# The low half of the split weights computed by GpSimd instead of VectorE, and VectorE's eight blocks as a loop

## The chip, the cores and the metric

One Trainium2 chip, one core. The number that counts is the device time of one launch in microseconds (us), the median of several runs. TensorE multiplies, VectorE (DVE in the rows), ScalarE (ACT) and GpSimd (POOL) do elementwise work, SyncE (SP) only issues transfers from HBM. All five run their own instruction streams and meet at semaphores.

## The reference

One layer for 256 prompt tokens and 64 decode tokens (320 in all), width 1024, all in float32:

```
proj = x @ w_in + b_in                     # 1024 -> 7 * 1024
xa, ga, b_gate, c_gate, v_sc, m_a, m_b = split(proj, 7)
h    = rglru(causal_dwconv(xa) + bias, ...)  # gates from 64x64 blocks, then a scan over time
y_a  = h * gelu(ga)
y_b  = b_gate * causal_dwconv(c_gate * v_sc)
mixed = (sigmoid(m_a) * y_a + sigmoid(m_b) * y_b) @ w_out
x    = layernorm(2 ** 0.25 * x + mixed)
x    = layernorm(2 ** 0.25 * x + moe(x))     # top 4 of 32 experts, clamped SwiGLU
```

## The kernel before

The kernel has three stages. The projection stage takes some 223 us, the output projection, layer norm and routing some 60, and the experts, two to a loop iteration, the rest.

**Projection.** `w_in` is cut into 56 pieces of 1024 x 128 weights, `NP = 7 * KC`. Piece q belongs to channel block c = q // 7 (128 channels) and to kind j = q % 7, in the order XA, CG, V, GA, BG, MA, MB. To get float32 accuracy from TensorE's faster fp32r form, each piece is split in two: `w_hi` is the piece rounded to fp32r, and `w_lo = raw - w_hi`. TensorE then adds three products for each piece (w_hi with x_hi, w_hi with x_lo, w_lo with x_hi; line 591, 24 matmuls a piece). `raw`, `w_hi` and `w_lo` are rings of `RING = 4` pieces.

For each piece the engines do this:

- SyncE loads `raw` (line 292) when `lo_ok` says that the subtraction four pieces earlier is done.
- ScalarE rounds it to `w_hi` (`split_high`, line 428). It runs three pieces ahead: before it takes the result of piece q it has split piece q + 3. For each piece it also moves the result out of PSUM with bias or function (lines 456 to 466).
- VectorE subtracts (`split_low`, line 801) and counts `lo_ok`.
- TensorE waits for `lo_ok`, then runs the 24 matmuls.

**The block on VectorE.** Besides the subtractions, VectorE has for each block a chain of some 45 instructions, almost each of which waits for the one before it (`link`). The *head* (lines 861 to 889) is two short convolutions, on the results XA, CG and V. The *tail* (lines 894 to 916) comes after the last piece of the block, the two gate matmuls (line 599) and ScalarE's functions `t_ok` and `sq_ok`: a reciprocal (903), the scan (912) and the mix, which counts `block_ok`. Since the buffer of CG is also the head's result, ScalarE doesn't take piece CG of block c + 1 before `block_ok` of block c (line 460), and it issues its instructions in order: the later `split_high` wait behind this one.

Before, the order is written out in Python: `for c in range(KC)`, with the subtractions of pieces 7c+4 to 7c+10 placed by hand inside block c (`ahead(4)` after line 864, `ahead(5)` after 878, `ahead(6)` to `ahead(9)` after 889, `ahead(10)` after 901).

**GpSimd** writes constants during the first 4 us (lines 398 to 410) and then has nothing to do until the final layer norm, where it does the multiply and the add of two token tiles (lines 416 and 418) while VectorE works on the statistics of the next tile.

**After the projection**, SyncE loads `w_out` in four parts over the rings `raw` and `w_hi` (line 329): part 0 when 54 subtractions are done, part 1 after 56, parts 2 and 3 when 54 and 56 pieces are multiplied. TensorE's output projection is line 609.

Of the kernel before, what the change touches and what calls it, by code (L numbers as in the profile page):

```python
# [15 lines left out]
KC = D // P  # L16
# [5 lines left out]
NP = 7 * KC  # L22
RING = 4
PB = 4
# [18 lines left out]
ALU = mybir.AluOpType  # L43
ACT = mybir.ActivationFunctionType
AX_X = mybir.AxisListType.X
F32 = mybir.dt.float32
# [10 lines left out]
LAST_SUMS = ((1, 6), (0, 4), (2, 0))  # L57
T_ORDER = (2, 0, 1)
XT_BANK = {2: 5, 0: 0, 1: 2}
K_PAIR = 4  # L60


class Chain:
# [11 lines left out]
def hybrid_layer(nc, x_prompt, x_sample, state_h, state_conv, state_sc, w_in, b_in, conv_a_w,  # L75
# [5 lines left out]
    with ctx:  # L81
# [17 lines left out]
        def place(name, shape, offset, dt=F32):  # L99
            return nc.alloc_sbuf_tensor_at(name, shape, dt, offset=base + offset)  # L100
# [31 lines left out]
        raw = place("raw", [P, RING, KC, P], DN)  # L132
        w_hi = place("w_hi", [P, RING, KC, P], DN + 2 * slot, F32R)
        w_lo = place("w_lo", [P, RING, KC, P], DN + 4 * slot, F32R)
# [107 lines left out]
        hi_ok, lo_ok = sem("hi_ok"), sem("lo_ok")  # L242
# [153 lines left out]
        @block.gpsimd  # L396
        def _(pool):
            pool.memset(ident[:, :], 0.0).then_inc(pool_own, 1)
            pool.memset(upper[:, :], 1.0).then_inc(pool_own, 1)
            pool.memset(ones[:, :], 1.0).then_inc(const_ok, 1)  # L400
            pool.wait_ge(pool_own, 2)
            pool.affine_select(out=ident[:, :], in_=ident[:, :], compare_op=ALU.not_equal, fill=1.0,
                               base=0, pattern=[[-1, P]], channel_multiplier=1).then_inc(const_ok, 1)

            pool.affine_select(out=upper[:, :], in_=upper[:, :], compare_op=ALU.is_gt, fill=0.0,
                               base=0, pattern=[[1, P]], channel_multiplier=-1).then_inc(const_ok, 1)
            pool.memset(wab, 0.0).then_inc(zero_ok, 1)
            pool.iota(iota[:, :], pattern=[[1, (NB + 1) * ROWS]], base=0, channel_multiplier=0,
                      allow_small_or_imprecise_dtypes=True).then_inc(const_ok, 1)
            pool.iota(row_no[:, :], pattern=[[0, 1]], base=0, channel_multiplier=1,  # L410
                      allow_small_or_imprecise_dtypes=True).then_inc(const_ok, 1)

            for q, (t, _) in enumerate(LAST_SUMS[:2]):
                n = TILES[t][1]
                pool.wait_ge(scaled_ok, q + 1)
                pool.tensor_tensor(x1[0:n, t, :], x1[0:n, t, :], ln2g[0:n, :], ALU.mult).then_inc(pool_own, 1)
                pool.wait_ge(pool_own, q + 3)
                pool.tensor_tensor(x1[0:n, t, :], x1[0:n, t, :], ln2b[0:n, :], ALU.add).then_inc(out_ok, 1)
# [373 lines left out]
        def _(dve):  # L792
            link = Chain(dve, dve_own)

            dve.memset(xa_p[:, 0:3], 0.0).then_inc(xa_free, 1)
            link(dve.memset(cv_p[:, 0:2], 0.0))

            def split_low(q):

                dve.wait_ge(hi_ok, q + 1)  # L800
                dve.tensor_tensor(w_lo[:, q % RING], raw[:, q % RING], w_hi[:, q % RING].bitcast(F32),  # L801
                                  ALU.subtract).then_inc(lo_ok, 1)

            split_low(0)
            for k in range(KC):
                dve.wait_ge(proj_taken, k + 1)
                dve.tensor_tensor(x_lo[:, k, :], PS[:, k % 6, 0:T], x_hi[:, k, :].bitcast(F32), ALU.subtract)\
                   .then_inc(xlo_ok, 1)
            split_low(1)
            dve.wait_ge(gates_taken, 1)  # L810
            dve.tensor_scalar(bhalf, prm[:, BIN + MA * KC:BIN + (MA + 2) * KC], 0.5, None, ALU.mult)
            dve.tensor_scalar(ghalf, prm[:, LBA:LBA + 2 * KC], 0.5, None, ALU.mult)
# [1 line left out]
            ez, ab, s1, q = (spt[:, k, :] for k in range(4))  # L814
# [2 lines left out]


            link(dve.tensor_scalar(sp2, q, 0.0, None, ALU.max))
            split_low(2)  # L820
            dve.wait_ge(prm_ok, 2)
            link(dve.tensor_scalar(s1, ez, 2.0, None, ALU.add))
            link(dve.reciprocal(q, s1))
# [15 lines left out]
                return dve.scalar_tensor_tensor(out=out, in0=in0, scalar=scalar, in1=in1, op0=op0, op1=op1)  # L839

            dve.wait_ge(wab_in, 64)
            split_low(3)
            for c in range(KC):
                def ahead(j):
                    if 7 * c + j < NP:
                        split_low(7 * c + j)

                def taken(j):
                    dve.wait_ge(proj_taken, c * 7 + (KC + j))

                def state(lo, n):
                    return stT[:, ds(c, 1), lo:lo + n].rearrange("p a r -> p (a r)")

                def rows_of(lo, n):
                    return so[:, ds(c, 1), lo:lo + n].rearrange("p a r -> p (a r)")

                def by_seq(ap, j):
                    return ap.rearrange("p (b j) -> p b j", j=j)


                dve.tensor_copy(wcur[:, :, :], wab[:, :, ds(c, 1), :].rearrange("p a c n -> p (a c) n"))\
                   .then_inc(wcur_ok, 1)

                link(dve.tensor_copy(xa_s[:, :, 0:3], by_seq(state(8, 24), 3)))
                ahead(4)
                taken(1)
                dve.tensor_scalar(pr(xc), xa_p[:, 0:SEQ], par(CAW, c), par(CAB, c), ALU.mult, ALU.add)
                link(dve.tensor_scalar(sm(xc), xa_s[:, :, 0:DS], par(CAW, c), par(CAB, c), ALU.mult, ALU.add))
                for j in range(1, 4):
                    stt(pr(xc), xa_p[:, j:j + SEQ], par(CAW + 8 * j, c), pr(xc), ALU.mult, ALU.add)  # L870
                    last = stt(sm(xc), xa_s[:, :, j:j + DS], par(CAW + 8 * j, c), sm(xc), ALU.mult, ALU.add)
                    if j < 3:
                        link(last)
                last.then_inc(xc_ok, 1)
                dve.tensor_copy(rows_of(9, 3), xa_p[:, SEQ:SEQ + 3])
                dve.tensor_copy(by_seq(rows_of(12, 24), 3), xa_s[:, :, DS:DS + 3]).then_inc(xa_free, 1)

                dve.tensor_copy(cv_s[:, :, 0:2], by_seq(state(32, 16), 2))
                ahead(5)
                taken(3)  # L880
                dve.tensor_tensor(cv_p[:, 2:2 + SEQ], pr(cgt), pr(vt), ALU.mult)
                link(dve.tensor_tensor(cv_s[:, :, 2:2 + DS], sm(cgt), sm(vt), ALU.mult))
                dve.tensor_scalar(pr(uc), cv_p[:, 0:SEQ], par(CBW, c), None, ALU.mult)
                link(dve.tensor_scalar(sm(uc), cv_s[:, :, 0:DS], par(CBW, c), None, ALU.mult))
                for j in range(1, 3):
                    stt(pr(uc), cv_p[:, j:j + SEQ], par(CBW + 8 * j, c), pr(uc), ALU.mult, ALU.add)
                    link(stt(sm(uc), cv_s[:, :, j:j + DS], par(CBW + 8 * j, c), sm(uc), ALU.mult, ALU.add))
                dve.tensor_copy(rows_of(36, 2), cv_p[:, SEQ:SEQ + 2])
                link(dve.tensor_copy(by_seq(rows_of(38, 16), 2), cv_s[:, :, DS:DS + 2]))

                for j in range(6, 10):
                    ahead(j)
                taken(7)
                link(stt(tmb, tmb, 1.0, bgt, ALU.add, ALU.mult))
                link(dve.tensor_tensor(tmb, tmb, uc, ALU.mult))
                link(stt(tma, tma, 1.0, gel, ALU.add, ALU.mult))

                dve.wait_ge(t_ok, c + 1)
                dve.wait_ge(xc_ok, c + 1)
                stt(ti, ti, 1.0, xc, ALU.add, ALU.mult)  # L900
                link(dve.tensor_scalar(aa, tr, 1.0, None, ALU.add))
                ahead(10)
                link(dve.reciprocal(rr, aa))  # L903
                dve.wait_ge(sq_ok, c + 1)
                dve.tensor_scalar(aa, rr, 2.0, -1.0, ALU.mult, ALU.add)
                link(dve.tensor_tensor(sq, sq, rr, ALU.mult))
                link(dve.tensor_tensor(ti, ti, sq, ALU.mult))

                link(dve.tensor_tensor(small[:, :], sm(aa)[:, :, 0], state(0, 8), ALU.mult))
                dve.memset(sm(aa)[:, :, 0], 0.0)  # L910
                link(dve.tensor_tensor(sm(ti)[:, :, 0], sm(ti)[:, :, 0], small[:, :], ALU.add))
                link(dve.tensor_tensor_scan(hh, aa, ti, 0.0, ALU.mult, ALU.add))
                dve.tensor_copy(rows_of(0, 1), hh[:, SEQ - 1:SEQ])
                dve.tensor_copy(rows_of(1, 8), sm(hh)[:, :, DS - 1])
                link(dve.tensor_tensor(tma, tma, hh, ALU.mult))
                dve.tensor_tensor(mixT[:, ds(c, 1), :].rearrange("p a t -> p (a t)"), tma, tmb, ALU.add)\
                   .then_inc(block_ok, 1)

            def statistics(t, n, src, h):

# [139 lines left out]
            def one_pair(p):  # L1060
                start, off = link.n, link.off
                link.off = p * K_PAIR + off
                for s in range(2):
# [17 lines left out]
                    weigh(e, b)  # L1081
                assert link.n - start == K_PAIR, link.n - start
                link.n = start
# [15 lines left out]
            link = Chain(dve, dve_end)  # L1099
# [37 lines left out]
```

## Time and profile before

| | |
|---|---|
| median of 3 runs | 1289.51 us (1287.65 to 1291.01) |
| profiled execution | 1289.51 us, span of its instructions 1287.7 us |
| TensorE busy | 1267.0 us, 98% of the span |
| VectorE busy | 481.9 us, 37% (21.1 of each 26.15 us of the projection stage) |
| ScalarE busy | 246.7 us |
| GpSimd busy | 12.8 us, 16 instructions |
| granted TensorE clock | 0.992 of full speed on average |

A row of the profile gives start and duration in us, engine, source line, operation, tile written <- tiles read, the shape, and in brackets how long the engine had been idle before it and what ended the idle time. PEld is TensorE's weight load.

### The profile page before, as it was taken

What the parts mean: (1) busy time and instruction counts of PE and PEld (TensorE: products, weight loads), DVE (VectorE), ACT (ScalarE), POOL (GpSimd) and SP (SyncE); (2) the same over time, 40 slices, a digit from 0 to 9 for tenths busy, and PEclk for the clock granted to TensorE, in tenths of its full rate; (3) what the DMA queues carried; (4) which work ended last, traced back from release to release, by engine and by line L of the source; (5) the groups of instructions that cost most, each with busy time, mean ns of one, the idle gap of its engine ahead of it and who ended that gap; (6) DMA issues with size and microseconds to landing.
All of it is one profiled execution on the core that took longest, in us unless ns stands there. A gap on an engine that the chain in (4) does not pass through costs nothing.

```text
span 1287.7 us, 16768 instructions
## 1 busy us (share of the span) xinstructions
PE 1267.0 (98%) x6213; PEld 569.9 (44%) x6213; DVE 481.9 (37%) x990; ACT 246.7 (19%) x391; POOL 12.8 (1%) x16
## 2 busy tenths in 40 slices
PE   9999999999999999999999999999999999999995
PEld 8999999363333333333333333333333333333331
DVE  6778887662222222222222223222222222222225
ACT  5555554021111111111111110111111111111111
POOL 1000000000000000000000000000000000000002
PEclk9999999999999999999999998999999999999998
DMA  9676445466899999999999998999999999999951
GB/s 253 197 228 214 147 139 194 170 248 278 348 404 416 414 416 414 418 411 418 411 417 413 416 411 322 415 406 417 415 417 416 412 415 414 414 413 417 418 210 41
DMA packets 136118, 442.82 MB, mean 344 GB/s; under 512 B 10728, under 2 KB 68216, under 8 KB 103294
## 3 DMA queue, kind: packets, MB, share of 16 engines
q1 hardware_dynamic: 135998, 442.29, 87.7%
q8 instruction: 13, 0.21, 0.1%
q10 hardware_dynamic: 96, 0.22, 0.0%
q14 instruction: 11, 0.09, 0.0%
HBM read 440.95 MB, written 1.53 MB: 344 GB/s over the span
## 4 chain that ended last, share of the span: by engine, by line
PE 85%; DVE 10%; issue 2%; ACT 2%; DMA 1%; POOL 0%; DVEq 0%; ACTq 0%; POOLq 0%
PE PS L730 35%; PE PS L760 17%; PE PS L693 8%; PE PS L680 7%; PE PS L723 4%; PE PS L591 4%; PE PS L686 3%; PE PS L609 2%; DVE w_lo L801 2%; DVE tiles L839 2%; PE PS L741 1%; DVE tiles L903 1%; PE PS L558 1%; PE PS L599 1%; DMA ring_dn<-in_w_out 1%
## 5 line engine op out<-in xcount | busy, mean ns | idle before, releaser
L730 PE MATMUL PS<-ring_gu,mid 128*64 128x512 f32 x1920 | 420.4, 595 | 0.0
L730 PEld LDWEIGHTS PS<-ring_gu,mid 128*64 128x64 f32 x1920 | 135.3, 137 | 283.7 <-issue 283.7
L1071 DVE TENSOR_SCALAR mid<-PS 128x512 f32<-128x512 f32 x32 | 22.1, 692 | 620.6 <-PE PS L730 620.6
L760 PE MATMUL PS<-ring_dn,mid 128*64 128x512 f32 x1024 | 226.8, 595 | 0.0
L1051 DVE TENSOR_TENSOR x_tok<-x_tok,PS 128x1024 f32<-128x1024 f32 (+1 forms) x96 | 117.0, 1218 | 73.2 <-PE PS L693 73.2
L591 PE MATMUL PS<-x_hi,w_hi 128*128 128x320 f32 x448 | 140.9, 315 | 1.3 <-DVE w_lo L801 1.3
L591 PE MATMUL PS<-x_hi,w_lo 128*128 128x320 f32 x448 | 138.4, 309 | 0.0
L591 PE MATMUL PS<-x_lo,w_hi 128*128 128x320 f32 x448 | 138.4, 309 | 0.0
L760 PEld LDWEIGHTS PS<-ring_dn,mid 128*64 128x64 f32 x1024 | 70.3, 137 | 152.5 <-issue 128.3
L530 ACT ACTIVATE mid<-mid 128x512 f32<-128x512 f32 x32 | 20.2, 630 | 516.5 <-DVE mid L1071 516.5
L693 PE MATMUL PS<-mid,gt_sb 64*128 64x512 f32 (+1 forms) x384 | 106.7, 632 | 0.0
L680 PE MATMUL PS<-x,mid 128*64 128x512 f32 (+1 forms) x396 | 95.5, 600 | 0.0
L591 PEld LDWEIGHTS PS<-x_hi,w_hi 128*128 128x128 f32 x448 | 84.1, 188 | 3.7 <-issue 3.1
L591 PEld LDWEIGHTS PS<-x_lo,w_hi 128*128 128x128 f32 x448 | 84.1, 188 | 0.6
L591 PEld LDWEIGHTS PS<-x_hi,w_lo 128*128 128x128 f32 x448 | 84.1, 188 | 0.0
L801 DVE TENSOR_TENSOR w_lo<-raw,w_hi 128x1024 fp32r<-128x1024 f32 x56 | 66.8, 1222 | 23.4 <-ACT w_hi L428 22.8
L538 ACT ACTIVATE mid<-PS 128x512 f32<-128x512 f32 x32 | 19.1, 597 | 239.7 <-PE PS L760 239.7
L723 PE MATMUL PS<-brow,mid 32*64 32x512 f32 x256 | 63.6, 615 | 0.2 <-ACT mid L521 0.2
L428 ACT ACTIVATE w_hi<-raw 128x1024 fp32r<-128x1024 f32 x56 | 59.0, 1053 | 7.5 <-DVE dsm L831 4.1
L680 PEld LDWEIGHTS PS<-x,mid 128*64 128x64 f32 (+1 forms) x396 | 25.3, 135 | 64.0 <-issue 63.9
L686 PEld LDWEIGHTS PS<-ident,mid 128*128 128x128 f32 x260 | 27.3, 140 | 50.3 <-ACT gt_sb L533 26.0
L839 DVE SCALAR_TENSOR_TENSOR mid<-mid 128x512 f32<-128x512 f32 x64 | 44.3, 692 | 6.5 <-ACT mid L530 5.4
(193 smaller groups left out, 733.0 us busy)
## 6 DMA issues: line engine op xcount, KB each, us to landing
ring_gu<-in_w_gu SPq DMA_DIRECT2D x240, 1024.0 KB, 8.4
ring_dn<-in_w_down SPq DMA_DIRECT2D x128, 1024.0 KB, 17.0
raw<-in_w_in SPq DMA_DIRECT2D x56, 512.0 KB, 5.1
ring_last<-in_w_gu SPq DMA_DIRECT2D x16, 1024.0 KB, 12.6
ring_dn<-in_w_out SPq DMA_DIRECT2D x4, 1024.0 KB, 5.9
x_tok<-in_x_prompt SPq DMA_DIRECT2D x1, 1024.0 KB, 6.5
out<-x SPq DMA_DIRECT2D x2, 512.0 KB, 2.6
ring_dn<-in_ln_g SPq DMA_DIRECT2D x1, 512.0 KB, 4.7
```

Source lines behind the costliest of these rows:

```text
L428: act.activation(w_hi[:, q % RING], raw[:, q % RING], ACT.Copy).then_inc(hi_ok, 1)
L591: last = mm(PS[:, j % 6, 0:T], w[:, q % RING, k, :], x[:, k, :], start=(k == 0 and n == 0), stop=(k == KC - 1 and n == 2))
L609: last = mm(out, mixT[:, k, t0:t0 + n], slot_out[:, k // 2, k % 2, a * HALF:(a + 1) * HALF], start=(k == 0), stop=(k == KC - 1))
L680: last = mm(PS[64 * a:64 * a + 64, XB, :], onehot[0:n, t, :], x1[0:n, t, a * HALF:(a + 1) * HALF], start=(t == 0), stop=(t == 2))
L686: last = pe.transpose(PS[:, TB, j * P:(j + 1) * P], src[:, j * P:(j + 1) * P], ident[:, :])
L693: last = mm(PS[0:n, CB[t] + a, :], gt_sb[64 * a:64 * a + 64, par, t0:t0 + n], y_sb[64 * a:64 * a + 64, :], start=True, stop=True)
L723: mm(PS[64 * a:64 * a + 64, b, :], esel[:, s, :], bgu[:, (2 * b + a) * HALF:(2 * b + a + 1) * HALF], start=True, stop=False)
L730: last = mm(PS[64 * a:64 * a + 64, b, :], xgT[:, k % 4, k // 4, :], gu_tile(s, k)[:, (2 * b + a) * HALF:(2 * b + a + 1) * HALF], start=Fal ...
L760: last = mm(PS[64 * a:64 * a + 64, XB, :], hT[:, k % 4, k // 4, :], ring_dn[:, u, o:o + HALF], start=(k == 0), stop=(k == KC - 1))
L801: dve.tensor_tensor(w_lo[:, q % RING], raw[:, q % RING], w_hi[:, q % RING].bitcast(F32), ALU.subtract).then_inc(lo_ok, 1)
L839: return dve.scalar_tensor_tensor(out=out, in0=in0, scalar=scalar, in1=in1, op0=op0, op1=op1)
L1051: dve.tensor_tensor(halves(y_acc[0:n, t, :]), halves(y_acc[0:n, t, :]), PS[0:n, bank:bank + 2, :], ALU.add).then_inc(c_taken, 1)
```

## The change

The 56 subtractions move from VectorE's stream to GpSimd's, as a loop of two iterations with 28 instructions each, behind the constants. VectorE keeps its chain, and its eight blocks become one `Fori` loop over c, so that the parameters, states and output rows of a block, and the semaphore values it waits for, are now addressed by a register. Nothing else moves: rings, loads, ScalarE's and TensorE's order are as before.

```
+            with pool.Fori(0, KC // PB) as g:
+                for q in range(7 * PB):
+                    pool.wait_ge(hi_ok, g * (7 * PB) + (q + 1))
+                    pool.tensor_tensor(w_lo[:, q % RING], raw[:, q % RING], w_hi[:, q % RING].bitcast(F32),
+                                       ALU.subtract).then_inc(lo_ok, 1)
...
-            def split_low(q):
-
-                dve.wait_ge(hi_ok, q + 1)
-                dve.tensor_tensor(w_lo[:, q % RING], raw[:, q % RING], w_hi[:, q % RING].bitcast(F32),
-                                  ALU.subtract).then_inc(lo_ok, 1)
-
-            split_low(0)
...
-            split_low(1)
...
-            split_low(2)
...
-            split_low(3)
-            for c in range(KC):
-                def ahead(j):
-                    if 7 * c + j < NP:
-                        split_low(7 * c + j)
-
+            with dve.Fori(0, KC) as c:
+                start, off = link.n, link.off
+                link.off = c * K_DENSE + off
...
-                ahead(4)
...
-                ahead(5)
...
-                for j in range(6, 10):
-                    ahead(j)
...
-                ahead(10)
...
+                assert link.n - start == K_DENSE, link.n - start
+                link.n = start
+                link.off = off
+            link.off = KC * K_DENSE
```

## Rows read from the trace of the kernel before

**Rows 1.** The page's first part: busy us, share of the span, instructions.
```profile
PE 1267.0 (98%) x6213; PEld 569.9 (44%) x6213; DVE 481.9 (37%) x990; ACT 246.7 (19%) x391; POOL 12.8 (1%) x16
```
**Rows 2.** The chain that ended last, projection stage: start, us, what.
```profile
15.07 24.84 PE PS L591 x168
...
62.29 3.77 PE PS L591 x24
66.06 1.09 PE PS L599 x4
...
88.45 3.77 PE PS L591 x24
```
**Rows 3.** One block of the projection stage by engine (window's us, then busy us).
```profile
145.60:171.80 26.20, 26.02 (x175) 25.45 (x174) 21.72 (x48) 14.91 (x22) 0.00 (x0) 1.00 0.50 140
```
**Rows 4.** Waits from 62 to 220 us, six blocks: us in total, times, longest.
```profile
ACT tiles L461 <- DVE mixT L916: 34.4, 6, 5.7
...
DVE w_lo L801 <- ACT w_hi L428: 12.1, 6, 2.0
DVE tiles L839 <- ACT tiles L466: 6.6, 6, 1.1
DVE tiles L839 <- ACT tiles L475: 4.2, 6, 0.7
...
PE PS L591 <- DVE w_lo L801: 1.3, 7, 0.2
```
**Rows 5.** Timeline of VectorE in one block: the hand-placed subtractions and the reciprocal.
```profile
151.26 2.14 DVE L903 RECIPROCAL tiles<-tiles 128x320 f32<-128x320 f32 x1
...
165.55 4.63 DVE L801 TENSOR_TENSOR w_lo<-raw,w_hi 128x1024 fp32r<-128x1024 f32 x4
```
**Rows 6.** Timeline of GpSimd: its last constant, and its four elementwise instructions.
```profile
4.00 0.14 POOL L410 IOTA row_no<- 128x1 f32 x1
1272.00 2.34 POOL L416 TENSOR_TENSOR x<-x,ring_gu 128x1024 f32<-128x1024 f32 x1 [1267.86 <-ACT x L545]
1274.41 2.34 POOL L418 TENSOR_TENSOR x<-x,ring_gu 128x1024 f32<-128x1024 f32 x1
1278.28 2.34 POOL L416 TENSOR_TENSOR x<-x,ring_gu 128x1024 f32<-128x1024 f32 x1 [1.53 <-ACT x L545]
1280.69 2.34 POOL L418 TENSOR_TENSOR x<-x,ring_gu 128x1024 f32<-128x1024 f32 x1
```
**Rows 7.** Timeline of VectorE in the final layer norm, first tile and second tile.
```profile
1269.88 0.22 DVE L839 SCALAR_TENSOR_TENSOR mv<-mv 128x1 f32<-128x1 f32 x1
...
1270.32 0.16 DVE L938 TENSOR_TENSOR mv<-mv 128x1 f32<-128x1 f32 x1
...
1273.00 0.16 DVE L934 RECIPROCAL mv<-mv 128x1 f32<-128x1 f32 x1 [0.34 <-ACT mv L542]
1273.20 1.15 DVE L839 SCALAR_TENSOR_TENSOR mv<-mv 128x1 f32<-128x1 f32 x1
...
1274.57 2.19 DVE L938 TENSOR_TENSOR mv<-mv 128x1 f32<-128x1 f32 x1
...
1278.95 1.28 DVE L839 SCALAR_TENSOR_TENSOR x<-PS,mv,ring_gu 64x1024 f32<-64x1024 f32 x1
```
**Rows 8.** VectorE by the edge of its expert loop, static and in the loop.
```profile
284.28 0.66 DVE L1015 TENSOR_SCALAR mid<-iota,posm,gateh 128x128 f32<-128x128 f32 x3
...
339.94 0.85 DVE L1015 TENSOR_SCALAR mid<-iota,posm,gateh 128x128 f32 x3
341.23 0.58 DVE L1009 TENSOR_SCALAR mid<-iota,posm 128x64 f32 x3 [0.43 <-issue]
```
**Rows 9.** VectorE at the start: second subtraction, and the end of the parameter chain.
```profile
15.62 1.23 DVE L801 TENSOR_TENSOR w_lo<-raw,w_hi 128x1024 fp32r<-128x1024 f32 x1 [0.46 <-ACT w_hi L428]
...
21.43 0.17 DVE L831 TENSOR_SCALAR dsm<-dsm 128x8 f32<-128x8 f32 x1
```
**Rows 10.** TensorE behind the projection: the wait for the last part of w_out.
```profile
230.66 29.95 PE L609 MATMUL PS<-ring_dn,mixT 128*64 128x512 f32 x72 [1.31 <-DMA ring_dn<-in_w_out]
```
**Rows 11.** Stretches by engine; behind POOL stands the granted TensorE clock.
```profile
229.00:230.00 1.00, 0.35 (x2) 0.00 (x0) 0.96 (x3) 0.00 (x0) 0.00 (x0) 1.00 1.00 410
230.00:231.00 1.00, 0.34 (x2) 0.23 (x4) 0.88 (x5) 0.00 (x0) 0.00 (x0) 1.00 1.07 430
...
771.00:772.00 1.00, 0.49 (x1) 0.29 (x2) 0.00 (x0) 0.46 (x1) 0.00 (x0) 1.00 1.03 410
...
775.00:776.00 1.00, 1.00 (x4) 0.30 (x6) 0.58 (x1) 0.00 (x0) 0.00 (x0) 0.50 1.04 434
...
780.00:782.00 2.00, 2.00 (x8) 0.55 (x6) 0.23 (x1) 0.00 (x0) 0.00 (x0) 0.57 0.00 0
```

More of the change, by code:

```diff
@@ L59 @@
 XT_BANK = {2: 5, 0: 0, 1: 2}
-K_PAIR = 4
+K_DENSE, K_PAIR = 20, 4
 class Chain:
```

## The prediction, made before the run

> **What bounds the kernel now.** I read the page's first part for the shares, the chain that ended last for the period of a block, the table of stretches and the waits for what each engine does in one block, and then the timelines of VectorE and GpSimd, above all where both work at the same time.
>
> TensorE is busy for 98% of the span [rows 1]. In the projection stage the chain shows the same piece of two successive blocks at 62.29 and 88.45, so a block takes 26.16 us [rows 2]. The first block, which had no stall, took 24.84 us for 168 matmuls (3.55 a piece) and 1.09 for the gates, 25.93 together [rows 2]. TensorE's only loss is thus some 0.21 us a block, and the waits name it: 1.3 us in seven places, for a subtraction on VectorE [rows 4]. VectorE is busy 21.7 us of 26.2 [rows 3], and it is ordered so that it just keeps up. The question is therefore whether anything that the change makes slower grows past these 26.16 us.
>
> **What is taken off VectorE.** A subtraction comes every 1.16 us when several stand in a row (4.63 for 4) [rows 5], so seven of them are 8.1 us of a block. VectorE waits for ScalarE (12.1 + 6.6 + 4.2) / 6 = 3.8 us a block [rows 4]. What is left of 26.16, its own chain of head and tail from start to start, is 26.16 - 8.1 - 3.8 = 14.2 us. Standing alone that leaves it plenty of room, and the stall of 0.21 us in each of seven blocks goes: 1.5 us. TensorE's wait of 1.31 us for the last part of w_out [rows 10] could go as well, since part 1 waits for the last subtraction and would no longer crowd part 3. If nothing else happened, the change would be worth 1.5 + 1.3 = 2.8 us.
>
> **What is put on GpSimd.** Its elementwise instruction of the same shape, 128x1024 float32 with two inputs, took 2.34 us in all four cases, and two behind each other start 2.41 apart [rows 6]. That is 7 x 2.41 = 16.9 us a block, inside 26.16, and 2.41 is below the 3.55 us of a piece. Standing alone GpSimd keeps up too. It is free from 4.14 us on [rows 6], and the first rounded piece is later than that, so the constants cost nothing.
>
> **What the two do to each other.** This is where the forecast is decided. In the final layer norm VectorE works on single columns while GpSimd runs its four instructions. For the first tile GpSimd is idle, and VectorE's line 839 takes 0.22 us and its line 938 0.16. For the second tile the same two take 1.15 and 2.19 us [rows 7]. Their ends are 1273.20 + 1.15 = 1274.35 and 1274.57 + 2.19 = 1276.76; GpSimd's instructions end at 1272.00 + 2.34 = 1274.34 and at 1274.41 + 2.34 = 1276.75 [rows 6]. Both have two inputs in SBUF. The reciprocal between them, with one input, took its 0.16, and a line 839 whose first input is in PSUM took 1.28 us under a running GpSimd instruction [rows 7]. So a VectorE instruction with two SBUF inputs does not run until the GpSimd instruction in progress is over. Almost all of VectorE's chain is of this kind: the convolutions and products of head and tail, and the scan. Whether the reverse holds, that GpSimd waits for such a VectorE instruction, can't be read here, since none ran in front of GpSimd's four.
>
> The Trainium skill, SBUF — State Buffer, section "Who interferes with whom", says that both directions hold: a VectorE instruction with two SBUF inputs and a GpSimd instruction that reads SBUF share one read interface, and the one issued second waits for the first to end. The trace agrees in the one direction that it shows. It also counts float32 copies and tensor-scalar operations among the holders of that interface. By the page the two streams are strictly serial, by the rows alone partly so; the sum for each is below.
>
> **The sum for a block, if they are serial.** VectorE's chain 14.2, plus GpSimd's 16.9, less the reciprocal, the one long instruction with a single input, which can lie under GpSimd's work: 2.1 [rows 5]. That is 29.0 us. The waits of 3.8 us do not cover GpSimd's work any more once VectorE is late, as then there is no wait. VectorE's loop adds its edge: in the expert loop the edge shows 0.43 us of issue time, with the loading of indices in it [rows 8]. I take 0.3 of the range 0 to 0.43. Register addresses cost between nothing (the three instructions of line 1009 take 0.58 in the loop) and 0.1 us for each of line 1015 (0.85 against 0.66 for three, so two gaps more by 0.19) [rows 8]; most instructions here are longer and have at most one such address, so I take nothing and keep 20 x 0.1 = 2 us a block for the upper end. The block becomes 29.3 us, 3.15 more than 26.16.
>
> The first block's end is not moved, since by then VectorE has not fallen behind; seven further blocks are: 7 x 3.15 = 22.0 us. What is late next is this: the tail's end, then ScalarE's taking of CG, which waits for it already 34.4 us in six blocks [rows 4], then the rounding behind it, then GpSimd, then TensorE at the sixth or seventh piece of the block.
>
> **The start.** The parameter chain ran from 16.7 to 21.6 us, behind the subtraction at 15.62 [rows 9], and ScalarE's fourth rounding waits for its end. It has some 12 instructions with two SBUF inputs, and pieces 1 and 2 will now be subtracted on GpSimd from about 15.6 to 20.4. The chain gains two subtractions (2.3 us) and is held up to twice, so it ends between 1 us earlier and 1.5 later. Piece 3 is wanted at 15.1 + 3 x 3.55 = 25.7; rounded by 24.1 and subtracted by 26.5 it is 0.8 us late. Range 0 to 1.5; I take 1.
>
> **Behind the projection** all shifts with it, since every later transfer is released by an event of TensorE or VectorE. GpSimd has no work in the tail of the last block. Part 1 of w_out is no earlier against the end than before if the last subtractions come late, so I count the 1.31 us of [rows 10] as kept; gone, it would give 1.3 back.
>
> **Sum.** 22.0 + 1.0 = +23 us on the profiled execution, 1289.5 (its span of 1287.7 and 1.8 around it), which is also the median: 1312.5, rounded 1313.
>
> **The rivals.**
>
> *Only VectorE waits.* If GpSimd starts at once whatever VectorE does, each of its seven instructions covers on average half an instruction of VectorE, 0.2 us (a full one is some 0.4). Then a block is 29.3 - 1.4 = 27.9, 1.75 more: 12 + 1 = +13, 1303. For it: the rows show that one direction alone. Against: with one shared resource there is little reason for a preference.
>
> *The port is shared, but the work fits better.* With GpSimd's instructions in VectorE's waits and under single-input instructions, only contending work counts: VectorE busy 21.7 - 8.6 (seven of 1.22) - 2.1 = 11.0, with 16.4 of GpSimd (seven of 2.34) 27.4, 1.25 a block: +9, 1298. Against: the order of the chain is fixed, and the rounded pieces come two or three together after the tail, just where VectorE wants to run its head.
>
> *No loss: the other side.* If the waits in the layer norm are a matter of the single-column instructions and not of the port, the stalls go and nothing comes: 1289.5 - 2.8 = 1286.7, within what this kernel's measurement can tell from no change (0.3%, 3.9 us). This holds from the point where GpSimd's 16.9 and VectorE's chain overlap by 5 us or more a block. Against it stand two ends that agree to 0.01 us with GpSimd's.
>
> *The clock falls as well.* TensorE would now idle some 3 us a block. After an idle time of 1.3 us at 229 to 231 the granted clock stayed at 1.00, but behind 0.7 us of idle time and weak use around 771 it stood at 0.50 from about 775 to 781 [rows 11]. At half clock for 6 us a block TensorE loses 3 us. As long as VectorE and GpSimd set the period this is covered; if not, up to 7 x 3 = 21 more: 1334. Register addresses at their upper end, 2 us a block, would give +14, 1327.
>
> **How the numbers follow.** Serial streams near 1313 (1304 to 1322): 60%. Only VectorE waits, or a better fit, 1294 to 1304: 14%. Clock or register addresses on top, above 1322: 17%. No loss, within 0.3%: 7%; a gain over 0.3% would need more than the 2.8 us found: 2%. The range reaches from the best fit, 1298, less 1, to 1334 and 1 more: 1297 to 1335. Slower has 60 + 14 + 17 = 91%, less 1 for a small effect: 90%, same 8%, faster 2%.
>
> **What would show it.** In the changed profile: GpSimd's 56 subtractions at 2.34 us or longer (longer only if it waits for VectorE); VectorE instructions of 0.5 us stretched up to 2.8; a block of 29 us or more between like pieces; TensorE waiting for w_lo on GpSimd some 3 us in each block but the first; ScalarE's wait for line 916 no shorter than 5 us. The forecast is wrong if VectorE's instructions keep their durations, if the period stays near 26, or if the clock falls in every block and TensorE sets the pace.

## The result: slower by 1.6%, and the profile after

The changed kernel takes 1309.3 us (median of 4 runs, 1308.47 to 1312.49) against 1289.64; the ratio is 1.0163, 95% interval 1.0142 to 1.0183, so some 21 us more (18 to 24). The forecast was 1313, with a range of 1297 to 1335. The profiled execution has a span of 1306.3 us, 18.6 more than that of before.

The page's first part, to be held against [rows 1]:

```profile
PE 1273.7 (97%) x6213; PEld 575.1 (44%) x6213; DVE 519.9 (40%) x934; ACT 246.3 (19%) x391; POOL 150.7 (12%) x72
```

VectorE has 56 instructions fewer, worth 66.8 us before, and is nevertheless 38 us busier. That is the whole case in one row: its own instructions have become longer. Here is one block of the changed kernel in VectorE's timeline, and GpSimd's in the same time:

```profile
174.57 0.49 DVE L903 TENSOR_TENSOR mixT<-tiles 128x320 f32 x1
...
176.56 2.83 DVE L834 SCALAR_TENSOR_TENSOR tiles<-dsm,tiles 128x256 f32<-128x256 f32 x2 [0.17 <-DVE tiles L859]
179.55 9.66 DVE L834 SCALAR_TENSOR_TENSOR tiles<-dsm,tiles 128x256 f32<-128x256 f32 x4 [0.15 <-DVE tiles L834]
...
195.30 2.15 DVE L890 RECIPROCAL tiles<-tiles 128x320 f32<-128x320 f32 x1
...
197.79 2.69 DVE L893 TENSOR_TENSOR tiles<-tiles 128x320 f32<-128x320 f32 x1
...
203.37 0.49 DVE L903 TENSOR_TENSOR mixT<-tiles 128x320 f32 x1
```
```profile
176.71 12.41 POOL L415 TENSOR_TENSOR w_lo<-raw,w_hi 128x1024 fp32r<-128x1024 f32 x5 [5.38 <-ACT w_hi L433]
195.26 4.88 POOL L415 TENSOR_TENSOR w_lo<-raw,w_hi 128x1024 fp32r<-128x1024 f32 x2 [6.14 <-ACT w_hi L433]
```

Line 903 ends a block, at 174.57 and 203.37 in its start times: a block takes 28.8 us. The six instructions of the first convolution (now line 834) took 2.1 us together before and take 12.5 now, exactly as long as GpSimd's five subtractions go on. The reciprocal keeps its 2.15. Line 893, 0.48 before, takes 2.69.

Single instructions of the same stretch, GpSimd's and VectorE's in turn, show how the two alternate (each row is from its own small window):

```profile
176.71 2.60 POOL L415 TENSOR_TENSOR w_lo<-raw,w_hi 128x1024 fp32r<-128x1024 f32 x1 [5.38 <-ACT w_hi L433]
176.97 2.43 DVE L834 SCALAR_TENSOR_TENSOR tiles<-dsm,tiles 128x64 f32<-128x64 f32 x1
179.28 2.41 POOL L415 TENSOR_TENSOR w_lo<-raw,w_hi 128x1024 fp32r<-128x1024 f32 x1
179.55 2.42 DVE L834 SCALAR_TENSOR_TENSOR tiles<-dsm,tiles 128x256 f32<-128x256 f32 x1 [0.15 <-DVE tiles L834]
181.64 2.59 POOL L415 TENSOR_TENSOR w_lo<-raw,w_hi 128x1024 fp32r<-128x1024 f32 x1
```

One VectorE instruction passes with each GpSimd instruction. GpSimd's take 2.60, 2.41 and 2.59 us, where the first of the kernel, with VectorE idle, took 2.35: about 0.25 more where one of 256 columns passed, 0.07 where one of 64 did. So GpSimd waits too, but only for the time in which the data go through (256 columns in 0.25 us), not to the end of VectorE's instruction, which takes 0.48 from 176.56 on and so ends 0.33 us after GpSimd's start. That is the direction which the trace of before could not show.

The waits of the changed kernel from 62 to 240 us, to be held against [rows 4]:

```profile
POOL w_lo L415 <- ACT w_hi L433: 75.9, 13, 7.2
ACT tiles L466 <- DVE mixT L903: 42.0, 6, 7.3
...
PE PS L604 <- DVE tiles L834: 12.8, 6, 2.7
...
PE PS L596 <- POOL w_lo L415: 0.6, 1, 0.6
```

VectorE's waits for ScalarE in the tail are gone. Apart from 0.3 us a block ahead of line 858 it is never without work, and it sets the period. TensorE is late, but not for a subtraction (0.6 us in all): it waits 12.8 us in six blocks at the gate matmuls, line 604, for the convolution `xc`.

**Where the 18.6 us lie.** From the chain: the first piece's matmuls start at 15.07 before and 16.52 after; the first block's gates at 39.91 and 43.76; the output projection at 223.98 and 245.38; the next step, the turning of x1 (L634, now L639), at 260.61 and 280.41; the last logits (L642, now L647) at 270.03 and 288.64.

```profile
218.21 1.34 PE PS L604 x4
219.55 24.76 PE PS L596 x168
244.31 1.08 PE PS L604 x4
245.38 35.03 PE PS L614 x96
280.41 1.67 PE PS L639 x16
...
288.64 1.99 PE PS L647 x16
```

That is +3.9 us up to the first block's gates, +17.5 in the seven others (21.4 - 3.9), of which the last, with only two GpSimd instructions left in it, runs freely in 25.8, -1.6 in the output projection, whose wait for w_out [rows 10] is gone (35.03 us without a break), and -1.2 after it. Together 18.6. The last of these is the clock's, as the same step shows, the turning of the last tile of x1, before and after (behind POOL the granted clock):

```profile
266.00:268.00 2.00, 2.00 (x12) 2.00 (x12) 0.27 (x2) 0.00 (x0) 0.00 (x0) 0.58 1.03 410
```
```profile
286.00:288.00 2.00, 1.97 (x18) 1.78 (x17) 0.10 (x1) 0.44 (x1) 0.00 (x0) 1.00 1.03 414
```

**The clock.** The stretches around two late gates (behind POOL, the granted clock):

```profile
158.00:160.00 2.00, 0.00 (x0) 0.00 (x0) 2.00 (x2) 0.53 (x1) 2.00 (x1) 1.00 0.70 198
...
162.00:166.00 4.00, 4.00 (x19) 4.00 (x18) 3.32 (x10) 3.90 (x6) 0.00 (x0) 0.57 0.37 107
...
188.00:190.00 2.00, 0.72 (x4) 0.48 (x3) 1.91 (x6) 0.53 (x1) 1.12 (x1) 1.00 0.84 247
190.00:192.00 2.00, 2.00 (x13) 1.76 (x13) 1.65 (x6) 1.15 (x3) 0.00 (x0) 1.00 0.83 237
```

Behind the idle time of 2.7 us that ends at 160.66 the clock is at its lower level, 1.2 GHz, for some 4 us; behind the 1.3 us that end at 189.44 it stays at 2.4. The length of the idle time alone does not decide it: behind the 2.65 us that end at 218.21 the clock stayed at 2.4 as well. The next `block_ok` comes 28.76 us after the one before in the first case and 28.80 in the second, so there the slower TensorE cost nothing.

In one block it did. At 73.15 the gates themselves ran at the lower clock, in 2.37 us instead of 1.34:

```profile
73.15 2.37 PE L604 MATMUL PS<-tiles 128*128 128x320 f32 x4 [2.65 <-DVE tiles L834]
```

GpSimd's last two subtractions then began at 80.00, 1.0 us behind the start of the reciprocal (79.00) and not with it (195.26 and 195.30 above). VectorE's line 892 took 1.42 us instead of some 0.4, and `block_ok` came 29.9 us after the one before. That the clock is the reason is read from this order; no run tests it.

### The profile page after: what moved, and what is told of

Read it like the earlier page. It is cut to its first block, busy times and chain, and to the rows that moved or that the text cites. A ratio compares the mean times of both kernels' runs of the same rounds, so it can differ in the third digit from the quotient of the medians.

```text
span 1306.3 us, 17158 instructions
## 1 busy us (share of the span) xinstructions
PE 1273.7 (97%) x6213; PEld 575.1 (44%) x6213; DVE 519.9 (40%) x934; ACT 246.3 (19%) x391; POOL 150.7 (12%) x72
## 4 chain that ended last, share of the span: by engine, by line
PE 82%; DVE 12%; issue 5%; ACT 1%; DMA 1%; DVEq 0%; SPq 0%; ACTq 0%
PE PS L735 34%; PE PS L765 17%; PE PS L698 8%; PE PS L685 7%; DVE tiles L834 5%; PE PS L728 4%; PE PS L691 3%; PE PS L614 3%; PE PS L596 2%; PE PS L746 1%; DVE tiles L893 1%; DVE tiles L890 1%; PE PS L706 1%; DMA x_tok<-in_x_sample 1%; PE PS L574 0%
## 5 line engine op out<-in xcount | busy, mean ns | idle before, releaser
L415 POOL TENSOR_TENSOR w_lo<-raw,w_hi 128x1024 fp32r<-128x1024 f32 x56 | 137.8, 2488 | 97.3 <-ACT w_hi L433 97.3
L596 PE MATMUL PS<-x_hi,w_hi 128*128 128x320 f32 x448 | 143.7, 321 | 0.6 <-POOL w_lo L415 0.6
L596 PE MATMUL PS<-x_lo,w_hi 128*128 128x320 f32 x448 | 141.2, 315 | 0.0
L421 POOL TENSOR_TENSOR x<-x,ring_gu 128x1024 f32<-128x1024 f32 x2 | 4.7, 2339 | 1052.9 <-ACT x L550 1052.9
L834 DVE SCALAR_TENSOR_TENSOR tiles<-dsm,tiles 128x256 f32<-128x256 f32 x80 | 101.3, 1306 | 6.0 <-DVE tiles L859 1.3
## 6 DMA issues: line engine op xcount, KB each, us to landing
ring_dn<-in_w_down SPq DMA_DIRECT2D x128, 1024.0 KB, 17.3
```

The source lines that it names most:

```text
L415: pool.tensor_tensor(w_lo[:, q % RING], raw[:, q % RING], w_hi[:, q % RING].bitcast(F32), ALU.subtract).then_inc(lo_ok, 1)
L596: last = mm(PS[:, j % 6, 0:T], w[:, q % RING, k, :], x[:, k, :], start=(k == 0 and n == 0), stop=(k == KC - 1 and n == 2))
```

## The experiments

All ratios are to runs of the kernel before in the same session; their medians were 1289.6 to 1291.0 us. The theory: VectorE and GpSimd share a read interface and the two streams add up on VectorE's chain. The rivals: VectorE's loop is what costs; any GpSimd instruction holds VectorE; a piece simply comes late because GpSimd is slow. Against the last stands the row above already: TensorE waited only 0.6 us in all for a subtraction.

**move_only.** The subtractions on GpSimd, VectorE's blocks written out.

```
-            with dve.Fori(0, KC) as c:
+            for c in range(KC):
```

> The subtractions stay on GpSimd, VectorE's eight blocks are written out again. If the shared read interface is the cause, the block stays near the 28.8 us of the changed kernel, less only what registers and the loop's edge cost VectorE (I estimate 0.4 to 0.8 us a block, from gaps between its dependent instructions that grew from 0.04 to about 0.15 us): 1304 to 1308 us. If the loop on VectorE is what lengthens the block, the period falls back to 26 us and the time to about 1288.

1304.76 us, ratio 1.0097 (1.0068 to 1.0126). So most of the loss comes with the subtractions alone; the loop adds some 4 us by the spans (1306.3 and 1302.4), and 8 by the two ratios, which come from different sessions and have wide intervals. `block_ok` comes every 28.5 us on average, in a pattern of 29.2, 29.2 and 27.2. The waits, 62 to 250 us:

```profile
ACT tiles L466 <- DVE mixT L901: 55.6, 6, 10.2
...
PE PS L596 <- POOL w_lo L415: 10.3, 4, 2.6
```

Here TensorE waits for w_lo, the place that I had forecast: with an earlier head `xc` is in time, and the next thing late is the subtraction behind ScalarE's late rounding. A copy with one input, 0.16 us before, is held as well:

```profile
154.75 2.34 DVE L864 COPY dsm<-dsm 128x3 f32<-128x3 f32 x1
```

**writes_only_loop and writes_only_unrolled.** GpSimd writes zeros and reads nothing.

```
-  pool.tensor_tensor(w_lo[:, q % RING], raw[:, q % RING], w_hi[:, q % RING].bitcast(F32), ALU.subtract)
+  pool.memset(w_lo[:, q % RING].bitcast(F32), 0.0)
```

> GpSimd writes zeros into w_lo instead of subtracting: it reads nothing, and the low half of the weights is left out of the result. TensorE does the same 24 matmuls a piece. VectorE keeps its loop. If GpSimd's reading is what holds VectorE, no VectorE instruction is stretched, TensorE is never late for its gates, a block is 25.9 us and the time 1286 to 1288. If any GpSimd instruction holds VectorE, each of the 56, with some 0.9 us, still stretches one: some 3 us more in VectorE's chain, which fits, but stretched rows would be seen. If the loop is the cause, the time stays near 1309.

> As writes_only_loop, but VectorE's blocks are written out. The difference between the two is the price of the loop on VectorE alone, without any contention. With VectorE far from the bound both should take the same time, 1286 to 1288, and VectorE's tail, from its first instruction to block_ok, should be 0.4 to 0.8 us shorter here. If the loop costs time by itself, this one is faster by some us.

1286.48 us, ratio 0.9967 (0.9949 to 0.9985), and 1287.19, ratio 0.9963 (0.9946 to 0.9979): with nothing read by GpSimd both are faster than before, and without the reading the loop costs no time. It does cost slack. VectorE's wait ahead of its tail, in the loop and written out:

```profile
144.63 0.49 DVE L832 SCALAR_TENSOR_TENSOR tiles<-tiles 128x320 f32<-128x320 f32 x1 [8.57 <-ACT tiles L469]
```
```profile
144.52 0.49 DVE L832 SCALAR_TENSOR_TENSOR tiles<-tiles 128x320 f32<-128x320 f32 x1 [9.81 <-ACT tiles L469]
```

The tail alone, from these instructions to `block_ok`, is 0.47 us longer in the loop, as estimated. The whole chain is 1.2 to 1.3 us a block longer, twice the 0.4 to 0.8 that I had put for a block. In the written-out run a copy of the head is held by a write (1.05 instead of 0.17) and sets the next instructions back by some 0.6 us, so the loop's own price is rather above this difference. And writing does collide with some forms. In the tail of the looped one:

```profile
149.77 0.94 DVE L890 TENSOR_SCALAR tiles<-tiles 128x320 f32<-128x320 f32 x1
150.63 0.47 DVE L891 TENSOR_TENSOR tiles<-tiles 128x320 f32<-128x320 f32 x1
151.13 0.49 DVE L892 TENSOR_TENSOR tiles<-tiles 128x320 f32<-128x320 f32 x1
```

The tensor-scalar instruction took 0.33 before and takes 0.94 under a GpSimd write; those with two inputs keep their 0.48.

**one_input.** GpSimd copies `raw`, one input.

```
+  pool.tensor_copy(w_lo[:, q % RING], raw[:, q % RING]).then_inc(lo_ok, 1)
```

> GpSimd copies raw into w_lo instead of subtracting, so it reads one input of 128x1024 and writes the same (the low half of the weights in the result is replaced by the weights themselves). If what holds VectorE is GpSimd's reading, two-input instructions are stretched again, by the copy's length, which I put between the 0.95 us of a write and the 2.34 of the subtraction, some 1.2 us: 7 x 1.3 = 9 us against 17 us a block, which fits into 25.7 us. The time is 1286 to 1290 and VectorE's rows show stretches of about 1.2 us. If two inputs on both sides are needed for a collision, nothing with two inputs is stretched, and the time is the same.

1285.36 us, ratio 0.9967 (0.9953 to 0.9980). The copy takes 1.04 us when alone, less than I had put. Two rows of VectorE and the GpSimd rows beside them:

```profile
149.82 1.24 DVE L892 TENSOR_TENSOR tiles<-tiles 128x320 f32<-128x320 f32 x1
...
155.42 1.46 DVE L832 SCALAR_TENSOR_TENSOR tiles<-dsm,tiles 128x256 f32<-128x256 f32 x2 [0.17 <-DVE tiles L857]
```
```profile
149.68 1.04 POOL L414 CAST w_lo<-raw 128x1024 fp32r<-128x1024 f32 x1 [0.47 <-ACT w_hi L431]
155.55 2.41 POOL L414 CAST w_lo<-raw 128x1024 fp32r<-128x1024 f32 x2 [4.83 <-ACT w_hi L431]
```

Two-input instructions are held again, by the copy's length; the time is just under my range. With write, one read and two reads, the rows of the three kernels separate the cause: it is GpSimd's reading that holds VectorE's two-input instructions. That seven times 1.04 fits into the slack and seven times 2.34 doesn't is the sum's account of the times; no run has a write as long as 2.34 us.

**halves.** Each subtraction as two of 128x512.

```
-  pool.tensor_tensor(w_lo[:, q % RING], ...).then_inc(lo_ok, 1)
+  pool.tensor_tensor(w_lo[:, q % RING, 0:4], ...)
+  pool.tensor_tensor(w_lo[:, q % RING, 4:8], ...).then_inc(lo_ok, 1)
```

> The changed kernel with each subtraction on GpSimd in two instructions of 128x512. If the interface is simply shared in time, the sum of reading is the same and each instruction adds its own fixed part (0.1 to 0.2 us, 7 a block): 1309 to 1316 us, with stretches of VectorE of 1.2 us, twice as many. If a VectorE instruction loses more than its share because it has to wait for a long instruction to end, shorter ones help, and the time falls to 1295 to 1305.

1306.86 us, ratio 1.0148 (1.0125 to 1.0171): not different from the changed kernel's 1.0163, and between my two ranges. Each half takes 1.26 to 1.64 us, and VectorE's first convolution 1.73 + 5.22 instead of 2.83 + 9.66, but copies, the first instructions of the second convolution and the start of the tail, free in the changed kernel, are now held. The stretches are half as long and twice as many.

**three_in_seven and five_in_seven.** Only the pieces named go to GpSimd, with a semaphore of their own (`lo2_ok`); the others stay where they were in VectorE's order.

```
+ON_POOL = (1, 2, 3)        # five_in_seven: (0, 1, 2, 3, 6)
+            for q in range(NP):
+                if q % 7 in ON_POOL:
+                    pool.wait_ge(hi_ok, q + 1)
+                    pool.tensor_tensor(w_lo[:, q % RING], ...).then_inc(lo2_ok, 1)
```

> The kernel before with three of seven subtractions on GpSimd (q % 7 in 1, 2, 3), VectorE's blocks written out. By the sum of the two streams: chain 14.2, four subtractions on VectorE 4.6, three on GpSimd 7.4, less 2.2 for the reciprocal: 24.0 us, below the 25.7 that TensorE needs. TensorE sets the period, 1285.5 to 1288.5. If each GpSimd instruction adds its seventh of the 20 us that the full change cost, it is 1290 + 3 x 2.5 = 1297.

> As three_in_seven with q % 7 in 0, 1, 2, 3, 6 on GpSimd. The sum of the streams: 14.2 + 2 x 1.16 + 5 x 2.45 - 2.2 = 26.6 us a block, 0.9 above TensorE's 25.7: six or seven blocks give 6 us, 1292 (1288 to 1297). A linear share of the full cost would be 1301; if only the overlap with VectorE's head counted, nothing.

Three: 1286.61 us, ratio 0.9977 (0.9960 to 0.9993), TensorE's blocks every 25.72 us, as forecast. Five: 1317.47 us, ratio 1.0217 (1.0198 to 1.0237), slower than all seven, where the sum gave 1292. Its waits, 62 to 245 us, its VectorE, two stretches of it, and the same two pieces in two blocks of TensorE's chain:

```profile
PE PS L606 <- DVE w_lo L817: 17.4, 6, 2.9
```
```profile
148.57 6.39 DVE L855 SCALAR_TENSOR_TENSOR tiles<-dsm,tiles 128x256 f32<-128x256 f32 x6
...
155.12 1.21 DVE L817 TENSOR_TENSOR w_lo<-raw,w_hi 128x1024 fp32r<-128x1024 f32 x1
```
```profile
156.00:158.00 2.00, 1.54 (x7) 1.55 (x8) 2.00 (x2) 0.00 (x0) 2.00 (x1) 0.69 0.22 50
158.00:160.00 2.00, 2.00 (x9) 2.00 (x9) 1.93 (x6) 0.00 (x0) 0.55 (x1) 0.50 1.05 314
```
```profile
127.59 7.29 PE PS L606 x48
...
156.46 8.84 PE PS L606 x48
```

A subtraction left on VectorE stands in program order behind the convolution that GpSimd stretches from 2.1 to 6.4 us. It comes at 155.12, TensorE has idled since 153.6, and its clock falls. VectorE then waits 4.7 us for TensorE's last piece. So the sum of two streams holds only where VectorE is never idle; here a ring through VectorE's head, the late subtraction, two pieces and the gates on TensorE, ScalarE's functions and VectorE's tail takes 30.4 us, although neither stream is full. The clock's part of it can be read: all six waits are of 2.9 us, behind five the clock fell and behind the one that ends at 127.59 it did not. There the two pieces take 7.29 us instead of 8.84, and the block 28.9 instead of 30.4. The clock thus costs 1.55 us a block, and without it five in seven would still miss the sum's 26.6.

**one_in_seven.** One subtraction a block on GpSimd, the one that VectorE waited for ahead of its reciprocal.

```
+            for q in range(3, NP, 7):
+                pool.wait_ge(hi_ok, q + 1)
+                pool.tensor_tensor(w_lo[:, q % RING], ...).then_inc(lo2_ok, 1)
...
-                ahead(10)
```

> The kernel before, with only the fourth subtraction of each block (q % 7 == 3, 8 of 56) on GpSimd, where VectorE otherwise waits for ScalarE's rounding ahead of its reciprocal; the others stay on VectorE, blocks written out. One GpSimd instruction a block falls under the reciprocal, so the interface costs one wait of at most 2.3 us where VectorE gains 2.0 of waiting and 1.2 of work. Expected: block_ok some 1 us earlier, TensorE's stall of 0.2 us a block gone (1.5 us in all) and the wait for w_out shorter: 1286 to 1288.5. If any mix of the two engines costs what the full move cost, a seventh of it, 3 us, is added: 1292.

1287.83 us, ratio 0.9964 (0.9946 to 0.9982). VectorE and GpSimd in one block, then TensorE's chain:

```profile
147.29 2.15 DVE L914 RECIPROCAL tiles<-tiles 128x320 f32<-128x320 f32 x1
149.48 2.38 DVE L916 TENSOR_SCALAR tiles<-tiles 128x320 f32<-128x320 f32 x1
```
```profile
149.25 2.43 POOL L420 TENSOR_TENSOR w_lo<-raw,w_hi 128x1024 fp32r<-128x1024 f32 x1 [23.31 <-ACT w_hi L438]
```
```profile
41.89 24.64 PE PS L604 x168
67.61 24.64 PE PS L604 x168
```

The rounded piece comes only as the reciprocal ends, so the one GpSimd instruction is hardly covered and holds the next one for 2.0 us; even so line 927, the block's last, starts 10.0 us after the gates end (154.76 against 144.76) where it took 11.0 before (156.66 against 145.62), and TensorE runs its blocks every 25.72 us without a stall.

**one_in_seven_busy and before_again.** Six more filler matmuls at the start; and the kernel before once more.

```
-            keep_busy(24, 7)
+            keep_busy(30, 7)
```

> one_in_seven with 30 instead of 24 filler matmuls at the start, so that TensorE doesn't idle the 0.6 us before the tokens land. In five of the profiles so far the clock stood at 0.50 for 4 to 10 us within the first 22 us, in the others not. If that idle time brings it about, the clock stays at 1.00 and the median falls by up to 1.5 us below one_in_seven: a ratio of 0.995 to 0.997. If it is a matter of the execution, nothing changes; then fillers that run past the landing cost up to 0.5 us.

> The kernel before, once more, for a second profile of its first 22 us. If the clock's fall at the start depends on the execution and not on the change, it can show here too, with an otherwise equal block period of 26.15 us; the first block then ends 1 to 3 us later than 41.0.

1286.89 us, ratio 0.9954 (0.9934 to 0.9974), not apart from one_in_seven; its clock stayed at 1.00 over the start, but the fillers ran past the landing and the first piece began at 16.57 instead of 14.45. Inconclusive. before_again, one run, 1287.55 us, had no fall of the clock at the start either and blocks of 26.14 us. Of the study's twelve profiles the clock fell within the first 22 us in five and stayed up in seven. It goes with the time that TensorE idles before the tokens land: of the six profiles with 0.57 to 0.92 us of it five fell (five_in_seven, with 0.80, did not), of the six with 0 to 0.28 none. The changed kernel idled 0.63 us there and fell, halves did not idle and did not fall. That idle time differs between executions of the same code, 0 in the profile of before and 0.28 in before_again. I take the fall for a matter of the execution; no code was profiled both with it and without it.

## Why the prediction was right, and where its steps missed

**The mechanism** was right, from the two stretched rows of the final layer norm [rows 7]: GpSimd's reading holds VectorE's two-input instructions to its end. Three kernels confirm it (write, one read, two reads). It is not the whole: tensor-scalar instructions and copies with one input are held by GpSimd's subtraction too, which the prediction priced nowhere. The reciprocal was held in no run, as the prediction had it. The size was near, 1309.3 for 1313, but partly by errors that cancel: on the profiled execution 23 us stand against 18.6, as blocks 22.0 against 17.5, start 1.0 against 3.9, and 0 against -1.6 and -1.2 behind the projection.

**The block** was put at 29.3 us and is 28.8. By its terms, from the block shown above (28.8 us from one line 903 to the next): VectorE's stretches are 12.57 - 2.1 for the first convolution and 2.69 - 0.48 in the tail, 12.7 together, so its own chain is 16.1, not 14.2 + 0.3. GpSimd's seven are 12.41 + 4.88 = 17.3, not 16.9. What of them is covered is 17.3 - 12.7 = 4.6, not 2.1. The chain was mis-sized because I let register addresses cost nothing and took 0.3 us for the loop: the writes-only pair shows 1.2 to 1.3 us a block, or somewhat more, for both. The cover was mis-sized because I counted the reciprocal alone. By the same rows, 4.88 - 2.2 = 2.7 us of GpSimd's pair lie under the reciprocal and its neighbours, and 12.41 - 10.5 = 1.9 us of its five under the convolution's own 2.1 us.

**How many blocks.** I took seven at +3.15; six are lengthened and the last is 0.3 us shorter than before, 17.5 us instead of 22. Six blocks at 28.8 give 15.9 of them. The rest lies in the first two intervals between gates, 43.76 to 73.15 and on to 102.96, which take 29.4 and 29.8 us: the first block's late VectorE, and the block in which the clock cost 1.1 us.

**Both directions.** The prediction took the two streams as serial, by a rule of the Trainium skill, SBUF — State Buffer, section "Who interferes with whom", beyond what the rows showed. The rows after show it: 2.60 and 2.41 us in turn. GpSimd's wait is 0.25 us where the rule, a wait to the end of VectorE's instruction, would give 0.33. The page's further statements, that a GpSimd instruction which only writes leaves two-input instructions alone and that tensor-scalar forms can collide, agree with the writes-only kernel: 0.47 against 0.94 us.

**What is late next** was wrong. I forecast TensorE waiting for w_lo at the sixth or seventh piece, some 3 us a block; it waits 2.1 us at the gates for VectorE's convolution, and 0.6 us in all for w_lo. The order that I described, late tail, late rounding, late subtraction, is what move_only shows, where VectorE's chain is shorter.

**The start** was put at +1 by the parameter chain, and this term failed in size and in its reason. The first gates are 3.9 us late. Of that 1.5 us come before the first piece and the rest within the first block, from TensorE's clock:

```profile
12.00:14.00 2.00, 2.00 (x8) 1.09 (x7) 1.28 (x4) 1.02 (x3) 0.00 (x0) 0.50 1.15 293
```

That fall comes ahead of any matmul that waits for the moved work, and other kernels of this study show it or don't. But these gates are not on the chain that ended last. From 16.76 to the gates at 218.21 that chain runs over VectorE, with short pieces of ScalarE, and its lateness is for the most part the change's:

```profile
16.76 2.26 DVE L807 TENSOR_SCALAR dsm<-dsm 128x16 f32<-128x16 f32 x1 [0.64 <-ACT dsm L442]
...
19.01 2.35 DVE L811 TENSOR_SCALAR dsm<-dsm 128x8 f32<-128x8 f32 x1
...
49.86 2.55 DVE L889 TENSOR_SCALAR tiles<-tiles 128x320 f32<-128x320 f32 x1
```

These have one input and took 0.17, 0.16 and 0.32 us before; GpSimd's subtractions hold them. The parameter chain ends at 25.0 instead of 21.6, where the prediction had 1 us earlier to 1.5 later, and the first `block_ok` comes at 58.25 instead of 52.05. The clock's share in that is about the 1.4 us by which this chain starts later (16.76 against 15.36 in halves, whose clock did not fall); the first `block_ok` of halves comes at 55.16. There, and in three_in_seven and five_in_seven, TensorE waits 1.7 to 2.0 us for the subtraction of piece 3, which the prediction had 0.8 us late.

**The wait for w_out** I counted as kept; it is gone, 1.6 us. The last subtraction ends 5 us ahead of TensorE's last piece (239.2 against 244.3) instead of 3.9.

**The clock** fell at three of the six late gates, as that rival had it in part. As VectorE set the period it cost next to nothing in two of these blocks and some 1.1 us in the one at 73.15; in five_in_seven, where TensorE is in the ring, it costs 1.55 us a block.

## What to carry to other kernels

Before moving elementwise work to GpSimd, list what VectorE does at that time: GpSimd's reading stopped VectorE's instructions with two SBUF inputs, and its tensor-scalar instructions and copies too, until GpSimd's instruction was over; the reciprocal was never held. Seven subtractions, 8.1 us of a block on VectorE, came back as 12.7 us of waiting. Move only as much as fits in VectorE's waits, and what the order has VectorE waiting for: one subtraction in seven gave 0.4% (0.9964), all seven cost 1.6%. A stretch costs most where something else stands behind it in program order; five in seven were slower than seven.

## What the runs showed of the hardware that I had not expected

GpSimd's delay by a VectorE instruction goes with its columns, 0.25 us for 256 and 0.07 for 64, where the instructions take 0.48 and 0.28 by themselves. A GpSimd subtraction holds a one-input copy of 128x3 for 2.34 us and a tensor-scalar instruction for 2.4, but not the reciprocal. A VectorE loop with register addresses lengthened a chain of some 45 dependent instructions by 1.2 to 1.3 us, with gaps of 0.15 us where 0.04 stood. And behind six idle times of 2.9 us in one kernel TensorE's clock fell five times and stayed up once, which took 1.55 us off that block.
